# Attention fillers of a hybrid decoder layer: the head norm's square and logarithm at other places, projection steps counted by the score put in, V steps single

**Profiler page.** How to read it: one execution, slowest core, us unless ns; L and a number is a source line. 1 busy time by engine, 2 the same in 40 slices (tenths; PEclk the granted TensorE clock), 3 DMA queues, 4 the chain that set the end, 5 groups by cost and what they waited for, 6 DMA issues and landing times.

```text
span 1797.0 us, 29705 instructions; the slowest of 8 cores (1781.1 to 1797.0 us)
## 1 busy us (share of the span) xinstructions
PE 1573.8 (88%) x11198; PEld 1026.1 (57%) x11198; DVE 769.3 (43%) x1203; ACT 685.7 (38%) x1156; POOL 143.3 (8%) x282
## 2 busy tenths in 40 slices
PE   1777888989989999899999999999579898988995
PEld 1443455556656665544444446888466666666761
DVE  2755445433333333221221222244517665864675
ACT  3765656555655565811111110133212332313221
POOL 0010201102002100011111100001010010000100
PEclk9988988999999999899999999999899999999998
DMA  9549997997997999747787735333489799797995
GB/s 238 192 89 117 118 113 100 118 117 109 107 123 108 119 106 127 176 108 130 126 140 129 117 70 174 115 117 117 85 180 247 180 217 253 169 229 182 222 251 206
DMA packets 57649, 266.96 MB, mean 149 GB/s; under 512 B 10656, under 2 KB 10912, under 8 KB 49376
## 3 DMA queue, kind: packets, MB, share of 16 engines
q0 software_dynamic: 27168, 152.06, 59.3%
q1 hardware_dynamic: 30336, 112.92, 18.9%
HBM read 408.61 MB, written 73.40 MB: 268 GB/s over the span
## 4 chain that ended last, share of the span: by engine, by line
PE 71%; DVE 10%; DMA 6%; issue 5%; ACT 5%; SPq 1%; DVEq 0%; ACTq 0%
PE psum L999 13%; PE psum L1126 12%; PE psum L1230 6%; PE psum L1146 6%; PE psum L1132 6%; DMA arena<-wbf 6%; PE psum L1011 6%; PE psum L1243 5%; DVE arena L1771 3%; PE psum L1106 3%; PE psum L1079 3%; DVE arena L1731 2%; PE psum L1195 2%; PE psum L1166 2%; ACT arena L1330 1%
## 5 line engine op out<-in xcount | busy, mean ns | idle before, releaser
L999 PE MATMUL psum<-arena 128*128 128x512 bf16 x1072 | 278.4, 399 | 1.9 <-DVE arena L1525 1.2
L1230 PE MATMUL psum<-arena 128*128 128x224 bf16 x2048 | 218.9, 260 | 15.9 <-DMA arena<-wbf 12.0
L1126 PE MATMUL psum<-arena 128*128 128x512 bf16 x1024 | 226.2, 379 | 0.0
L1230 PEld LDWEIGHTS psum<-arena 128*128 128x128 bf16 x2048 | 196.9, 98 | 48.0 <-issue 20.4
L1370 ACT ACTIVATE arena<-psum 128x512 bf16<-128x512 f32 x320 | 174.3, 572 | 74.8 <-PE psum L1079 61.1
L999 PEld LDWEIGHTS psum<-arena 128*128 128x128 bf16 x1072 | 105.2, 102 | 113.2 <-issue 31.4
L1126 PEld LDWEIGHTS psum<-arena 128*128 128x128 bf16 x1024 | 100.2, 98 | 120.6
L1525 DVE SCALAR_TENSOR_TENSOR arena<-psum,arena 64x512 bf16<-64x512 f32 (+1 forms) x121 | 90.6, 749 | 149.3 <-ACT arena L1339 148.5
L1771 DVE TENSOR_TENSOR arena<-psum,arena 128x1024 f32<-128x1024 f32 x128 | 150.3, 1220 | 3.9 <-PE psum L1255 3.5
L1243 PE MATMUL psum<-arena 128*128 128x512 bf16 x512 | 123.6, 392 | 19.4 <-DVE arena L1753 6.3
L1454 ACT ACTIVATE arena<-psum,arena 64x512 bf16<-64x512 f32 x128 | 87.4, 683 | 125.5 <-PE psum L1243 124.7
(11 more groups left out here) (165 smaller groups left out, 1801.2 us busy)
## 6 DMA issues: line engine op xcount, KB each, us to landing
wbf<-wexp POOLq DMA_DIRECT2D x108, 512.0 KB, 45.8
arena<-wbf SPq DMA_DIRECT2D x108, 512.0 KB, 13.6
arena<-wexp POOLq DMA_DIRECT2D x84, 512.0 KB, 10.9
arena<-win POOLq DMA_DIRECT2D x58, 512.0 KB, 11.5
arena<-xs SPq DMA_DIRECT2D x24, 1024.0 KB, 8.1
arena<-wobf SPq DMA_DIRECT2D x18, 1024.0 KB, 5.1
wobf<-wo POOLq DMA_DIRECT2D x8, 1024.0 KB, 64.6
arena<-wup POOLq DMA_DIRECT2D x16, 512.0 KB, 12.8
```

The costliest lines, as they stand in the source:

```text
L999: r = e.matmul(PS(s["bank"], 0, s["width"]), lhsT=wslot[slot][:, k, :], rhs=rhs, start=(k == 0), stop=(k == 15))
L1126: r = e.matmul(PS(bank), lhsT=wt[:, k, :], rhs=hTo[:, k, tl:tl + 512], start=(k == 0), stop=(k == 15))
L1230: r = e.matmul(PS(bank, f * 256, f * 256 + 4 * CAP), lhsT=Wv[:, k, :], rhs=X[:, k, e4 * 4 * CAP:(e4 + 1) * 4 * CAP], start=(k == 0), stop= ...
```

**Old kernel.**

| | us |
|---|---|
| median of 3 runs | 1805.8 |
| lowest and highest run | 1798.91, 1847.48 |
| the profiled execution, its time | 1798.72 |
| its span, core 0 (the slowest) | 1797.0 |
| spans of the 8 cores | 1781.1 to 1797.0 |
| mean granted TensorE clock of core 0 | 0.965 |
| TensorE matmul busy | 1573.8 (88%) |
| VectorE busy | 769.3 (43%) |
| ScalarE busy | 685.7 (38%) |

**Computes.**

```python
h = rms_norm(x, g_mix)
qa, ka, va, qb, kb, vb, gate_a, gate_b = jnp.split(h @ w_in, cuts, axis=-1)
qa, ka = rms_norm(qa_by_head, q_norm_swa), rms_norm(ka_by_head, k_norm_swa)      # head dim 64
qb, kb = rms_norm(qb_by_head, q_norm_moba), rms_norm(kb_by_head, k_norm_moba)
y_a = swa_attention(qa, ka, va, sinks) @ w_up_swa      # 16 heads, window 128
y_b = moba_attention(qb, kb, vb) @ w_up_moba           # 16 heads, own block + top 3 of the past 256-key blocks
x = x + (sigmoid(gate_a) * y_a + sigmoid(gate_b) * y_b) @ w_out
x = x + hierarchical_moe(rms_norm(x, g_ffn), ...)      # 16 experts, top 2 in the top group
```

**Patch.** The head norm's square is no longer put at once but into the list `later`, so that it comes behind the exponential of its unit; its logarithm gets a place of its own behind the sum. Steps are now counted against the unit whose score is being put (three ahead) in place of the unit whose product is, up to the last but one unit of a segment. The four steps of a V job are no longer kept together when gate steps are put between them: the gate chain stands behind V steps 3, 5, 6, 8, 10 and 12, and the empty steps are gone except for the pair without V. The first pair's MoBA jobs are cut among the sliding-window segments by cost and at given steps.

```diff
--- before.py
+++ after.py
@@ -192,7 +192,9 @@
     def headnorm(job, width, gain, outs, after):
         i = n["norm"]
         n["norm"] += 1
-        put("norm_square", i=i, job=job["job"], bank=job["bank"], width=width)
+
+        def square():
+            put("norm_square", i=i, job=job["job"], bank=job["bank"], width=width)
 
         def sums():
             put("norm_sum", i=i, width=width, free=bank2_free[0])
@@ -206,8 +208,10 @@
                 hn_of[o[0][:2]] = i + 1
             if after is not None:
                 n["kmean"] += 1
+        defer(square)
         defer(lambda: None)
         defer(sums)
+        defer(lambda: put("norm_ln", i=i, width=width))
         bank_serial[job["bank"]] = defer(scale)
 
     def fm_job(slot, half, lo, width, gain, outs, after=None):
@@ -372,19 +376,17 @@
         for h in range(2):
             jobs.append(fm_job(qslot, "own", h * 512, 512, 2, [(("QA", 2 * buf, 0, h * 512), 0, 64),
                                                                (("QA", 2 * buf + 1, 0, h * 512), 64, 128)]))
-        gs = [call_job(fn, c) for c, fn in gate_steps(p)]
-        vj = [v_job(g, t0) for g, t0 in vjobs]
-        if not vj:
-            vj = [call_job(lambda: None, 1.5) for _ in range(4)]
-        jobs.append(vj[0])
-        for i, gj in enumerate(gs):
-            if 1 + i < len(vj):
-                jobs.append(vj[1 + i])
-            else:
-                jobs.append(call_job(lambda: None, 0.8))
-            jobs.append(gj)
-        jobs += vj[1 + len(gs):]
-        return jobs
+        cuts = [1 + 4 * i for i in range(7)]
+        steps = flatten(jobs)
+        between = flatten([v_job(g, t0) for g, t0 in vjobs]) or [(0.45, [lambda: None])] * 13
+        chain = dict(zip((3, 5, 6, 8, 10, 12), gate_steps(p)))
+        for i, step in enumerate(between):
+            if i % 4 == 0:
+                cuts.append(len(steps))
+            steps.append(step)
+            if i in chain:
+                steps.append((chain[i][0], [chain[i][1]]))
+        return steps, cuts
 
     def moba_units(p):
         buf = p % 2
@@ -430,7 +432,7 @@
         for seg, (us, steps) in enumerate(segs):
             total = sum(c for c, _ in steps)
             for i, u in enumerate(us):
-                units.append((u, seg, total * min(1.0, (i + 1) / (len(us) - depth - 1.0))))
+                units.append((u, seg, total * min(1.0, (i + 1) / (len(us) - 2.0))))
         pos_ = [0] * len(segs)
         spent = [0.0] * len(segs)
 
@@ -448,17 +450,17 @@
             units[j][0]["S"]()
         for j in range(depth - 1):
             units[j][0]["E"]()
-        for i, (u, seg, upto) in enumerate(units):
+        cur = 0
+        for i, (u, _, _) in enumerate(units):
             u["PV"]()
             if i + depth < m:
-                nseg = units[i + depth][1]
-                if nseg != seg and pos_[seg] >= 0:
-                    fill(seg, 1e9)
+                coming, seg, upto = units[i + depth]
+                if seg != cur:
+                    fill(cur, 1e9)
                     flush_to(pushed[0])
-                    pos_[seg] = -1
-                units[i + depth][0]["S"]()
-            if pos_[seg] >= 0:
-                fill(seg, upto)
+                    cur = seg
+                coming["S"]()
+                fill(cur, upto)
             if i + depth - 1 < m:
                 units[i + depth - 1][0]["E"]()
             if u.get("F") is not None:
@@ -499,30 +501,25 @@
     flush_to(pushed[0])
     put("exp_sinks")
 
-    job0 = moba_jobs(0)
-    nj = len(job0)
-    cutn = [round(nj * (x + 1.6) / 9.2) for x in range(7)] + [nj]
-    swa_jobs, bounds = [], []
+    steps0, cuts0 = moba_jobs(0)
+    total0, done0 = sum(c for c, _ in steps0), 0
+    segs = []
     for p in range(8):
-        swa_jobs += (swa_q_jobs(p + 1) if 0 < p < 7 else []) + job0[(cutn[p - 1] if p else 0):cutn[p]]
-        bounds.append(sum(len(j["steps"]) for j in swa_jobs))
-    flat = flatten(swa_jobs)
-    segs = []
-    prev = 0
-    for p in range(8):
-        hi = bounds[p] if p < 7 else len(flat)
-        segs.append((swa_units(p), flat[prev:hi]))
-        prev = hi
+        steps = flatten(swa_q_jobs(p + 1)) if 0 < p < 7 else []
+        while done0 < len(steps0) and (p == 7 or done0 not in cuts0 or sum(c for c, _ in steps0[:done0]) < total0 * (p + 1.6) / 9.2):
+            steps.append(steps0[done0])
+            done0 += 1
+        segs.append((swa_units(p), steps))
 
     def early_loads():
         put("early_loads", jobs=n["job"])
     for p in range(8):
-        jobs = moba_jobs(p + 1) if p < 7 else []
+        jobs = moba_jobs(p + 1)[0] if p < 7 else []
         if p == 0:
-            jobs = [call_job(lambda: None, 1.0), call_job(lambda: put("ones_1"))] + jobs
+            jobs = jobs[:5] + [(0.0, [lambda: put("ones_1")])] + jobs[5:]
         if p == 7:
-            jobs = [call_job(lambda: None, 1.0), call_job(early_loads, 0.1), call_job(lambda: None, 1.0)]
-        segs.append((moba_units(p), flatten(jobs)))
+            jobs = [(1.0, [lambda: None]), (0.1, [early_loads]), (1.0, [lambda: None])]
+        segs.append((moba_units(p), jobs))
     stream(segs)
     return plan, n, conv_todo
 
@@ -1328,7 +1325,7 @@
                 w.wait_ge(sem["proj"], s["job"] + 1)
                 w.wait_ge(sem["norm_sum"], i - 1)
                 e.activation(out=sqb[i % 2][:, 0:width], in_=PS(s["bank"], 0, width), func=AF.Square).then_inc(sem["norm_square"], 1)
-            elif kind == "norm_sum":
+            elif kind == "norm_ln":
                 i, width = s["i"], s["width"]
                 w.wait_ge(sem["norm_sum"], i + 1)
                 w.wait_ge(sem["norm_out"], i - 1)
```

**Estimate beforehand.** The prediction took TensorE as the limit in attention, busy 456 of 500 us from 300 to 800 us, so only its waits could be won: 7 + 3 + 3 + 8 = 21 us off 1805.8 gives 1785 us, range 1766 to 1806.

**After the run.** Slower: a run takes 1.4% more time than it did.

| | before | after |
|---|---|---|
| median, us | 1802.36 (4 runs) | 1825.67 (4 runs) |
| lowest and highest, us | 1797.94, 1847.48 | 1824.68, 1832.5 |
| ratio, 95% interval | | 1.014 (1.0118 to 1.0163) |
| the profiled execution, its time | 1798.72 | 1824.68 |
| its span on the slowest core | 1797.0 (core 0) | 1822.9 (core 3) |

A forecast was written before the change was run, and what follows sets the result against it.

The forecast's parts named there:

- The change acts in the two attention stages: Before 800 us, in sliding-window attention and MoBA, only TensorE's waits can be won; stages behind pass the gain on.
- How many entries are popped: In attention the list holds five entries; two, the square and the empty one, are popped at the unit's end.
- The way to the other side: In attention some 60 norm sums wait 0.6 us more, 36 us, against 7 won: near 1835 us; slower, chance 0.07.
- Selection transposes, 7 us: In MoBA, two real V steps of 0.88 us ahead take 7 us off the transposes' 9.1 us wait for VectorE.
- the gate: In MoBA its 6.0 us wait stays, since its copy is still put with it.
- The norm's sums, 3 us off: From 300 to 800 us, the 19.4 us wait mostly stays; some sums slip behind a step, 3 us off.
- The value product in MoBA, 3 us off: Of its 6.6 us wait, 3 go: steps fill a segment's last units, the exponential no longer stands behind the square.
- Sliding window, 8 us off: The value product's 22.5 us wait falls by perhaps 8 us, the exponential not being held behind square or logarithm.

**Why the prediction was wrong.**

The main cause of the measured 1.4% is a count. While x is loaded and normed, one deferred entry is popped ahead of each projection step, and a job has four steps. The change makes the head norm's list five entries long. The fifth, the norm's product, which frees the job's PSUM bank, is then put only ahead of the very step that needs that bank, and often behind the norm and the transposes of a later tile of x. TensorE waits for it, up to 7.08 us at a time and 37.2 us in all on core 3 (3.8 before), and the first score of attention moved from 115.9 to 147.2 us (mean of the cores). Two empty entries in the list of the kernel before, with square and logarithm where they were, gave 1838.91 us (ratio 1.0213) and a first score at 157.0 us; the change with only the empty entry dropped in that stage, four entries, gave 1789.1 us (ratio 0.9946) and 112.6 us.

Point by point:

- **"The change acts in the two attention stages."** This is the step that failed. The forecast of 1785 us, 21 us off, counted no term for the loading stage, which uses the same head norm and the same list. That stage cost 31.3 us; the attention stages gave 3.3 + 4.9 = 8.2. With the norm's old order put back in the loading stage alone, the kernel took 1802.27 us (ratio 0.9991).
- **How many entries are popped.** The forecast did count five entries, but by the rule of attention, where one entry is popped at each step and one or two more at a unit's end. The loading stage has no units: it pops one for each step, and there the fifth entry comes too late.
- **The way to the other side.** It named a norm chain that is a place longer, which is what costs, and its 1835 us were nearer than the forecast. But that is chance: it laid the loss on 0.6 us at each norm's sum in attention, 36 us in all. In the stretch from 300 to 800 us those sums waited 22.4 us in place of 19.4, 3 us more, and with the norm's new places alone, on the kernel before, they waited no longer in MoBA (18.7 us in place of 19.2, mean of the cores). The loss came from the product in the loading stage.
- **Selection transposes, 7 us.** Right: 9.1 us of waiting became 0.0 with two real V steps ahead of them. But the gate, which was to keep its 6.0 us, now waits 11.3 us for its small copy on VectorE, and over half of the gain is given back. In the traces a block's output, 0.68 us on VectorE, now stands ahead of that copy at six of seven gates. Both go with the steps: with the norm's old order everywhere the transposes wait 0.0 us and the gate 10.2 in MoBA, with the norm's new places alone 9.2 and 6.7 (mean of the cores).
- **The norm's sums, 3 us off.** The sums kept their place right behind the square, as was argued, but the 3 us were not won: 22.4 in place of 19.4. Here too it is the steps: with the norm's old order everywhere the sums of MoBA wait 20.9 us (mean of the cores; 19.2 before).
- **The value product in MoBA, 3 us off.** It waits 5.3 us in place of 6.6. MoBA as a whole went from 453.1 to 448.2 us.
- **Sliding window, 8 us off.** The wait itself fell as forecast: over the stage the value products waited 13.5 us in place of 23.2 (mean of the cores). But projections waited 15.1 us in place of 2.0, most of it for weights, and the stage gained 3.3 us. With the norm's old order in the loading stage alone, projections waited 17.8 us and the stage gained nothing, 191.3 us against 190.8. The wait for weights goes with the new steps and cuts: the five kernels that have them show 10.7 to 15.9 us of it in this stage (mean of the cores), the three with the old ones at most 0.2. These weights share a queue with the conversions of expert weights; what it would give with fewer conversions was not tried. The 3.3 us themselves appear only where the loading stage is long as well (187.5 us with the norm's new places alone too); with the norm's new places kept in attention and a short loading stage sliding window took 189.5 to 191.3 us.

The part meant for attention is thus worth little. The whole change with the norm's old order kept in the loading stage gave 0.1%, within its interval of nothing; with the empty entry dropped there it gave 0.5%, of which the first score, 3.3 us ahead of the kernel before, is a part. The steps and cuts without the norm's new places gave 0.3%.

**What to carry to other kernels.**

A list of deferred work that is popped once for each step has a length that it can hold without loss: the number of steps until its result is needed. Whoever adds an entry counts the steps in every stage that uses the list, the one that fills the pipeline at the start above all, since nothing else there covers the wait. And when steps are moved in a stage whose DMA engines are nearly full (busy share 0.87 to 0.97 in sliding window before), look first at whether their weights still come in time.

**What the runs showed of the hardware.**

Idle time on TensorE cost more than itself. On core 3 the loading stage grew by 33.8 us (114.2 to 148.0); TensorE was busy 59.5 us in it before and 69.5 after, for the same 568 matmuls, so 10 of the 33.8 us are slower matmuls and 23.8 us are idle time. The granted clock shows it: over the whole stage its mean is 0.94 before and 0.84 after. The windows view of core 3 from 50 to 114 us, before and then after (busy time and instructions of PE, PEld, DVE, ACT, POOL; clock, DMA share, GB/s):

```profile
50.00:114.00 64.00, 49.18 (x485) 31.86 (x483) 45.06 (x41) 50.63 (x94) 1.23 (x3) 0.99 0.49 140
```

```profile
50.00:114.00 64.00, 39.97 (x305) 25.69 (x304) 34.61 (x30) 34.01 (x61) 0.00 (x0) 0.80 0.39 129
```

The mean clock of the stretch is 0.99 of 2.4 GHz before and 0.80 after, so part of it was spent at the lower level, 1.2 GHz; the 16 matmuls behind the wait of 7.08 us took 5.31 us, where 16 matmuls of the same shape took 3.61 us in the kernel before (core 3):

```profile
71.60 3.61 PE L999 MATMUL psum<-arena 128*128 128x512 bf16 x16
```

The Trainium skill has the rule for the direction ("TensorE: Matmul & The Clock Gate", What's actually happening: the default state is throttled, and activity releases the throttle); the trace agrees, with 0.80 where TensorE's groups waited 24.0 us in that stretch, 7.08 us of it at a time, and 0.99 where they waited 13.5.
